# Two merge gates whose weight units are all split in high and low parts

## The chip, the cores and the metric

The kernel runs on the 8 cores of one Trainium2 chip, each core running the same program on its own data. The time is that of the slowest core, in device microseconds. The median of 3 runs before the change is 733.98 us (733.65 to 734.39).

## The reference

One layer of a streaming encoder over 512 prompt rows and 32 sample rows of width 1024, in fp32:

```
x = x + 1/2 * SwiGLU_1(RMSNorm(x))                       # FFN1, 1024 -> 2 x 2816 -> 1024
h = RMSNorm(x);  h @ w_in -> GLA q|k|v|gate|low-rank, SWA q|k|v, merge gates g_A|g_B
o_A = gated linear attention;  o_B = chunked sliding-window attention
m = sigmoid(g_A) * (o_A @ w_branch_gla) + sigmoid(g_B) * (o_B @ w_branch_swa)
x = x + m @ w_out
x = x + 1/2 * SwiGLU_2(RMSNorm(x));  final RMSNorm       # FFN2
```

The merge gates g_A and g_B are two products of h with 1024 x 1024 weights each. They are what the change touches.

## The kernel before

Every core holds up to 512 prompt columns for the parts of the recurrence that need all of the past, and produces 64 prompt rows and 32 sample rows of its own (96 rows, `NO`). FFN1 and the keys and values of GLA run over 512 columns (`full_block`); queries, gates, branches, output projection and FFN2 run for the 96 own rows alone.

**Units.** All weights are loaded as 209 units of 128 x 1024 fp32 (512 KB), in the order of `STEPS`: FFN1 (units 0 to 67), the mixing stage (68 to 142), FFN2 (143 to 208). A 1024-column projection has two blocks q of 512 columns, and each block has four units (parts 0 to 3); GB0.1 is gate B, block 0, part 1. The order of the mixing stage is written out by hand in `mixing_order` (L84 to L117), where units alternate with small steps of the two attentions: LV (levels of the recurrence), AV and OT (window attention), VT (turning values), PS (prefix state), OX (recurrent output). PE runs the steps in this order, and so do ACT and DVE with their shares of each.

**Split and raw units.** Most units are split for PE: ACT copies the unit to a rounded high part `wH` (`split`, L905), then POOL (L591) or DVE (`low`, L1068) subtracts it from the raw unit, which gives the low part `wL`. PE then does three products for each of the two 128-row tiles of a part: high weights with the high and the low part of x, low weights with the high part of x (`own_part`, L632). Some units are used raw instead (`NATIVE_PARTS`, L189): PE multiplies the raw fp32 unit with fp32 x, one matmul for each tile, and neither ACT, POOL nor DVE touches the unit (`native_part`, L648). Before, parts 1 and 3 of SQ, GQ, GR, GA, GB, BS, BG and WO and part 3 of each FFN2 input block are raw.

**Who makes low parts.** `low_on_pool` (L265) gives POOL every unit from 2 on up to BS0.0 (`U_LATE`); behind it DVE makes them. GA1.2 and GA1.3 stand behind BS0.0 in the order.

**Buffers and queues.** There are four `wH`/`wL` pairs, six from BS0.0 on, taken in turn by the units that are split; ACT waits until PE is done with the unit that had the pair before (L896 to L904). The split of a unit is issued on ACT three units ahead of PE, five from BS0.0 on. There are four raw buffers in the first part of the mixing stage. More come free behind AV5, LV3, PS3 and OX3 (`FREED_BY`, L259), up to 15. SP issues all loads in the order of the units (`load`, L544): the load of a unit waits until the unit that had the raw buffer before is done, which is PE's end for a raw unit (L559) and the end of the low part for a split one (L562), or until the attention step in `FREED_BY` is done (L567). A waiting load holds up all loads behind it.

**Inputs of the gates.** At the start of the mixing stage (step NM 1 on DVE, L1148 to L1173) the normed rows `osum` are written as a high and a low part, `hO`, for split units and as fp32, `hO32`, for raw ones. Each holds the half of the rows that its units need.

Of the kernel before, what the change touches and what calls it, by code (L numbers as in the profile page):

```python
# [23 lines left out]
ALU = mybir.AluOpType  # L24
ACT = mybir.ActivationFunctionType
F32 = mybir.dt.float32
# [51 lines left out]
KT_UNIT = UC // BC  # L78
# [107 lines left out]


STEPS, N_UNITS = program_order()
NATIVE_PARTS = {"SQ": (1, 3), "GQ": (1, 3), "GR": (1, 3), "GA": (1, 3), "GB": (1, 3), "BS": (1, 3), "BG": (1, 3), "WO": (1, 3), "F2I": (3,)}  # L189
NATIVE = {units[0] for kind, name, units, b in STEPS if kind in NATIVE_PARTS and name[1] in NATIVE_PARTS[kind]}  # L190
SPLIT_RANK = [sum(v not in NATIVE for v in range(u + 1)) for u in range(N_UNITS)]
PARTED = {kind for kind, name, units, b in STEPS if kind not in ("F1I",) and isinstance(name, tuple)}
# [99 lines left out]
def build(nc, a, outs):  # L292
# [4 lines left out]
    with ExitStack() as ctx:  # L297
        def sem(name):
            return ctx.enter_context(nc.semaphore(name))
# [47 lines left out]
        hO32 = whole.place("hO32", [P, KD // 2, NO])  # L347
# [4 lines left out]
        hO = r.place("hO", [P, KD, 2, NO], F32R)  # L352
# [29 lines left out]
        osum = r.place("osum", [P, KD, NO])  # L382
# [92 lines left out]
        s_hO = sem("s_hO")  # L475
# [25 lines left out]
        def arrived(u):  # L501

            s, _, turn = RAW_SLOT[u]
            return s_raw[s], 16 * turn
# [538 lines left out]
        def _(dve):  # L1043
            links = 0

            def link(ins):

                nonlocal links
                links += 1
                ins.then_inc(s_dve, 1)  # L1050
                dve.wait_ge(s_dve, links)
# [6 lines left out]
            def copy(dst, src):  # L1058
                return dve.tensor_scalar(dst, src, 1.0, None, ALU.mult)  # L1059
# [18 lines left out]
            def add_squares(n, k):  # L1078

                dve.wait_ge(s_sq, KD * n + k + 1)  # L1080
                dve.tensor_tensor(sqsum[:, :], sqsum[:, :], sqs[:, k % 2, :], ALU.add).then_inc(s_acc, 1)
                dve.wait_ge(s_acc, (KD - 1) * n + k)
# [15 lines left out]
            def all_parts(xHL, signal):  # L1098

                link(copy(xHL[:, :, 0], osum[:, :, :]))  # L1100
                dve.tensor_tensor(xHL[:, :, 1], osum[:, :, :], xHL[:, :, 0].bitcast(F32), ALU.subtract
                                  ).then_inc(signal, 1)

            def normed(cols, source):

                n = cols.stop - cols.start
                return dve.tensor_tensor(osum[:, :, cols], xT[:, :, source],
                                         rstd[:, source].unsqueeze(1).broadcast_to([P, KD, n]), ALU.mult)
# [21 lines left out]
            for kind, name, units, b in STEPS:  # L1130
# [14 lines left out]
                if kind == "NM":  # L1145
                    if name == 0:
                        dve.wait_ge(s_rstd, 1)
                    elif name == 1:  # L1148
                        add_squares(1, KD - 1)

                        dve.tensor_copy(xf[:, :, 0:OWN], xT[:, :, PRE:T])
                        dve.tensor_copy(xf[:, :, OWN:NO], xT[:, :, S0:W0]).then_inc(s_xf, 1)

                        for k in (kst_o, kst_s):
                            dve.memset(k[0:SHD, 1, :], 0.0)
                            dve.memset(k[SHD:P, 0, :], 0.0)

                        dve.wait_ge(s_rstd, 2)
                        normed(slice(0, OWN), slice(PRE, T))
                        link(normed(slice(OWN, NO), slice(S0, W0)))  # L1160
                        link(dve.tensor_tensor(osum[:, :, :], osum[:, :, :], vec[:, G_MIX:G_MIX + KD].unsqueeze(2)
                                               .broadcast_to([P, KD, NO]), ALU.mult))
                        for q in range(NB):
                            k = slice(2 * q * KT_UNIT, (2 * q + 1) * KT_UNIT)
                            k32 = slice((2 * q + 1) * KT_UNIT, (2 * q + 2) * KT_UNIT)
                            link(copy(hO[:, k, 0], osum[:, k]))
                            dve.tensor_tensor(hO[:, k, 1], osum[:, k], hO[:, k, 0].bitcast(F32), ALU.subtract)
                            m = dve.tensor_copy(hO32[:, q * KT_UNIT:(q + 1) * KT_UNIT], osum[:, k32])
                        m.then_inc(s_hO, 1)

                        dve.memset(qebo[:, :, OWN:NO], 0.0)
                        dve.memset(qebs[:, :, 0:OWN], 0.0)
                        link(dve.memset(lev[:, 0, :, OWN:NO], MASKED))  # L1173
                    else:
                        dve.wait_ge(s_xsq, NB * (name - 1))
                        dve.tensor_tensor(xsum, xsq[:, 0:1], xsq[:, 1:2], ALU.add).then_inc(s_xsum, 1)
                    if name == 3:
                        dve.wait_ge(s_rstd, 4)
                        dve.wait_ge(s_fin_row, 16)
                        for q in range(NB):  # L1180
                            c = slice(q * BC, (q + 1) * BC)
                            dve.scalar_tensor_tensor(out=xt[:, c], in0=xt[:, c], scalar=rs, in1=fin_row[:, c],
                                                     op0=ALU.mult, op1=ALU.mult).then_inc(s_y, 1)
                    continue
# [41 lines left out]
                elif kind == "XT":  # L1226

                    k = slice(4 * name, 4 * name + 4)
# [10 lines left out]
                elif kind in WINDOWED:  # L1239
# [3 lines left out]
                    if kind == "SK":  # L1243

                        dve.wait_ge(s_mixin, 16 * 4)
                        for g in range(SKV):
                            rows = slice(g * SHD, (g + 1) * SHD)
                            copy(kst_o[rows, g, :], kT[rows, 0:KEYS_O])
                            m = copy(kst_s[rows, g, WIN:KEYS_S], kT[rows, KEYS_O:NWIN])
# [15 lines left out]
                elif kind == "QT":  # L1265
                    q = out[:, 0:4 * NO].rearrange("p (j t) -> p j t", j=4)
# [93 lines left out]
                elif kind == "GP":  # L1360
# [8 lines left out]
                    for c0, c1 in ((0, OWN), (OWN, NO)):  # L1369
                        m = dve.tensor_tensor(kdo[:, :, c0:c1],  # L1370
                                              bo[:, :, c1 - 1:c1].broadcast_to([P, GH, c1 - c0]), bo[:, :, c0:c1],
                                              ALU.subtract)
# [21 lines left out]
                elif kind == "LV":  # L1394
# [9 lines left out]
                    for i, f in enumerate(LEVELS):  # L1404
                        n = level_tokens(f)
                        late = A[0:NO, name, 0:n].rearrange("p (a t f) -> p a t f", t=2, f=f)[:, :, 1, :]
                        m = dve.tensor_tensor(late, late,  # L1407
                                              alev[0:NO, i, 0:n // 2].rearrange("p (a f) -> p a f", f=f), ALU.add)
# [159 lines left out]
```

## Time and profile before

| | |
|---|---|
| median of 3 runs | 733.98 us |
| the profiled execution | 731.63 us, its span 729.8 us |
| slowest and fastest core of it | core 0, 729.8 us; core 5, 724.5 us |
| PE busy | 705.6 us, 97% |
| DVE busy | 410.8 us, 56% |
| ACT busy | 246.6 us, 34% |
| POOL busy | 240.6 us, 33% |
| instructions | 7959 |

The profile is one execution on the slowest core. Times in it are microseconds from the first instruction. FFN1 ends at about 393 us, the mixing stage at about 621, and the rest is FFN2. A row of the timeline gives start, duration, engine, line, operation, the tiles written and read, shapes, how many equal instructions in sequence it stands for, and in brackets the idle time of the engine before it with what ended that. Matmuls overlap in the pipeline, so the length of a step of PE is read from its start to the start of the next step.

### The profile page before, as it was taken

Reading aid. Unit: us, or ns where it says so; the run is one execution under the profiler, and the core shown is the slowest. Engines: PE = TensorE matmul, PEld = TensorE weight load, DVE = VectorE, ACT = ScalarE, POOL = GpSimd, SP = SyncE. Lnnn points to the kernel's source line nnn. Section 1 sums busy time; section 2 is a strip of 40 time slices with the busy share of each in tenths; the row PEclk is TensorE's granted clock in tenths of the full one; section 3 lists DMA queues with packets and bytes.
Section 4 is the critical chain, followed back from the end, with each engine's and each line's share of the span. In section 5 each row is a group of like instructions: output and inputs, shape, how many; then the busy total and the mean of one; then the engine's idle time right before and its main releaser. Section 6 shows DMA issues by size and latency. Waiting matters only on the chain.

```text
span 729.8 us, 7959 instructions; the slowest of 8 cores (724.5 to 729.8 us)
## 1 busy us (share of the span) xinstructions
PE 705.6 (97%) x2993; PEld 514.7 (71%) x2993; DVE 410.8 (56%) x621; ACT 246.6 (34%) x312; POOL 240.6 (33%) x103
## 2 busy tenths in 40 slices
PE   7899999999999999999999998999999999999995
PEld 4688888888888888888888655777766645566663
DVE  4596645546546441121116476787952587798795
ACT  5442222222222213121222234343221334755574
POOL 1356444444544444434443443444332000000000
PEclk9999999999999999999999999999999999999999
DMA  8423332223223223332333345553767399999992
GB/s 273 138 86 116 98 104 88 90 92 108 86 88 112 80 80 104 85 104 79 109 97 120 131 144 161 157 144 87 231 184 222 93 313 326 343 318 341 319 339 97
DMA packets 33078, 114.69 MB, mean 157 GB/s; under 512 B 4352, under 2 KB 4960, under 8 KB 33040
## 3 DMA queue, kind: packets, MB, share of 16 engines
q1 hardware_dynamic: 30752, 110.00, 48.1%
q10 hardware_dynamic: 2288, 4.18, 2.0%
q8 instruction: 24, 0.39, 0.2%
q14 instruction: 14, 0.11, 0.1%
HBM read 112.56 MB, written 1.70 MB: 157 GB/s over the span
## 4 chain that ended last, share of the span: by engine, by line
PE 73%; DMA 13%; DVE 9%; ACT 2%; issue 2%; ACTq 0%; POOL 0%; SPq 0%; DVEq 0%
PE bank L597 71%; DMA raw<-f 10%; DMA raw<-mix 2%; DVE hL L1122 1%; DVE wL L1068 1%; DMA raw<-f1i 1%; DVE A L1407 1%; ACT wH L905 1%; DVE kg L1112 0%; PE bank L825 0%; PE bank L663 0%; DVE osHL L1059 0%; DVE gb L1295 0%; DVE kst_s L1059 0%; POOL wL L591 0%
## 5 line engine op out<-in xcount | busy, mean ns | idle before, releaser
L591 POOL TENSOR_TENSOR wL<-raw,wH 128x1024 fp32r<-128x1024 f32 (+1 forms) x99 | 240.4, 2432 | 313.6 <-ACT wH L905 313.5
L905 ACT ACTIVATE wH<-raw 128x1024 fp32r<-128x1024 f32 (+1 forms) x168 | 174.5, 1045 | 241.0 <-PE bank L597 127.3
L597 PE MATMUL bank<-hH,wH 128*128 128x512 f32 (+1 forms) x472 | 186.3, 398 | 0.3 <-POOL wL L591 0.3
L597 PE MATMUL bank<-hL,wH 128*128 128x512 f32 (+1 forms) x472 | 183.4, 391 | 2.7 <-DVE hL L1122 2.7
L597 PE MATMUL bank<-hH,wL 128*128 128x512 f32 (+1 forms) x472 | 182.0, 391 | 0.0
L597 PEld LDWEIGHTS bank<-hL,wH 128*128 128x128 f32 x472 | 88.4, 188 | 25.0 <-DVE hL L1122 3.5
L597 PEld LDWEIGHTS bank<-hH,wH 128*128 128x128 f32 x472 | 88.6, 188 | 23.3 <-issue 2.5
L597 PEld LDWEIGHTS bank<-hH,wL 128*128 128x128 f32 x472 | 88.5, 188 | 21.0
L1068 DVE TENSOR_TENSOR wL<-raw,wH 128x1024 fp32r<-128x1024 f32 x69 | 82.6, 1223 | 16.5 <-ACT wH L905 15.4
L597 PE MATMUL bank<-wH,hO 128*96 128x512 f32 x204 | 70.6, 427 | 1.1 <-DVE wL L1068 0.5
L597 PE MATMUL bank<-hidH,wH 128*128 128x512 f32 x176 | 69.5, 395 | 0.0
L597 PE MATMUL bank<-hidL,wH 128*128 128x512 f32 x176 | 69.5, 395 | 0.0
L597 PE MATMUL bank<-hidH,wL 128*128 128x512 f32 x176 | 69.5, 395 | 0.0
L1195 DVE TENSOR_TENSOR fp<-bank,rstd 128x512 f32<-128x512 f32 x22 | 15.2, 693 | 90.8 <-PE bank L597 90.7
L1205 DVE SCALAR_TENSOR_TENSOR xT<-bank,xT 128x512 f32<-128x512 f32 x8 | 5.5, 692 | 100.8 <-PE bank L597 100.8
L1199 DVE TENSOR_TENSOR fp<-fs,fp 128x512 f32<-128x512 f32 x22 | 52.4, 2381 | 0.7
L943 ACT ACTIVATE ft<-fg 128x512 f32<-128x512 f32 x22 | 13.9, 632 | 111.2 <-DVE fg L1192 111.1
L597 PEld LDWEIGHTS bank<-wH,hO 128*96 128x96 f32 x204 | 31.9, 162 | 21.7 <-issue 9.2
L597 PE MATMUL bank<-wL,hO 128*96 128x512 f32 x102 | 40.1, 393 | 0.0
L597 PEld LDWEIGHTS bank<-hidH,wH 128*128 128x128 f32 x176 | 33.0, 187 | 8.2
L597 PEld LDWEIGHTS bank<-hidL,wH 128*128 128x128 f32 x176 | 33.0, 187 | 8.0
L597 PEld LDWEIGHTS bank<-hidH,wL 128*128 128x128 f32 x176 | 33.0, 187 | 8.0
(241 smaller groups left out, 691.3 us busy)
## 6 DMA issues: line engine op xcount, KB each, us to landing
raw<-mix SPq DMA_DIRECT2D x75, 512.0 KB, 6.1
raw<-f SPq DMA_DIRECT2D x66, 512.0 KB, 17.7
raw<-f1i SPq DMA_DIRECT2D x44, 512.0 KB, 3.4
raw<-f1o SPq DMA_DIRECT2D x16, 448.0 KB, 3.3
raw<-f1o SPq DMA_DIRECT2D x8, 512.0 KB, 3.5
xT<-x ACTq DMA_DIRECT2D x2, 512.0 KB, 7.3
xT<-x SPq DMA_DIRECT2D x2, 512.0 KB, 11.7
tab<-table ACTq DMA_DIRECT2D x1, 626.5 KB, 7.5
```

What stands on the lines that cost most here:

```text
L591: pool.tensor_tensor(low[:, 0:n], raw[RAW_SLOT[u][0]][:, 0:n], high[:, 0:n].bitcast(F32), ALU.subtract).then_inc(s_low_pool, 1)
L597: return pe.matmul(out, lhsT, rhs, start=start, stop=stop, skip_group_check=True)
L905: act.activation(wH[s][:, 0:n], raw[RAW_SLOT[u][0]][:, 0:n], ACT.Copy).then_inc(s_wH, 1)
L943: act.activation(ft[:, :], fg[:, :], ACT.Tanh, scale=0.5).then_inc(s_tanh, 1)
L1068: dve.tensor_tensor(part[:, 0:n], raw[RAW_SLOT[u][0]][:, 0:n], high[:, 0:n].bitcast(F32), ALU.subtract).then_inc(s_low_dve, 1)
L1122: dve.scalar_tensor_tensor(out=hL[:, k], in0=xT[:, k], scalar=vec[:, G_FFN1 + k:G_FFN1 + k + 1], in1=hH[:, k].bitcast(F32), op0=ALU.mult, ...
L1195: empty(dve.tensor_tensor(fp[:, :], out[:, :], rstd[:, :], ALU.mult), b)
L1199: link(dve.tensor_tensor(fp[:, :], fs[:, :], fp[:, :], ALU.mult))
L1205: empty(dve.scalar_tensor_tensor(out=xT[:, name], in0=out[:, :], scalar=0.25, in1=xT[:, name], op0=ALU.mult, op1=ALU.add), b)
L1407: m = dve.tensor_tensor(late, late, alev[0:NO, i, 0:n // 2].rearrange("p (a f) -> p a f", f=f), ALU.add)
```

## The change

Parts 1 and 3 of the two gates GA and GB leave `NATIVE_PARTS`. These eight units (GB0.1, GB0.3, GB1.1, GB1.3, GA0.1, GA0.3, GA1.1, GA1.3) get a high and a low part like the others. Since they read the high and low parts of all rows, `hO` is filled over all of `osum` by `all_parts` (L1098, one copy and one subtraction over 128 x 768), and `hO32` still gets the halves that SQ, GQ and GR read.

```
-NATIVE_PARTS = {"SQ": (1, 3), "GQ": (1, 3), "GR": (1, 3), "GA": (1, 3), "GB": (1, 3), "BS": (1, 3), "BG": (1, 3), "WO": (1, 3), "F2I": (3,)}
+NATIVE_PARTS = {"SQ": (1, 3), "GQ": (1, 3), "GR": (1, 3), "BS": (1, 3), "BG": (1, 3), "WO": (1, 3), "F2I": (3,)}
...
                         for q in range(NB):
-                            k = slice(2 * q * KT_UNIT, (2 * q + 1) * KT_UNIT)
                             k32 = slice((2 * q + 1) * KT_UNIT, (2 * q + 2) * KT_UNIT)
-                            link(copy(hO[:, k, 0], osum[:, k]))
-                            dve.tensor_tensor(hO[:, k, 1], osum[:, k], hO[:, k, 0].bitcast(F32), ALU.subtract)
-                            m = dve.tensor_copy(hO32[:, q * KT_UNIT:(q + 1) * KT_UNIT], osum[:, k32])
-                        m.then_inc(s_hO, 1)
+                            dve.tensor_copy(hO32[:, q * KT_UNIT:(q + 1) * KT_UNIT], osum[:, k32])
+                        all_parts(hO, s_hO)
```

## Rows read from the trace of the kernel before

**Rows 1.** The page: bytes moved in the span's 40 equal slices.
```profile
GB/s 273 138 86 116 98 104 88 90 92 108 86 88 112 80 80 104 85 104 79 109 97 120 131 144 161 157 144 87 231 184 222 93 313 326 343 318 341 319 339 97
```
**Rows 2.** Stretches, core 0: length, busy PE, PEld, DVE, ACT, POOL (instructions), clock, DMA share, GB/s.
```profile
526.40:568.10 41.70, 41.38 (x184) 29.43 (x185) 16.41 (x44) 9.07 (x13) 11.97 (x5) 1.00 0.64 189
568.10:577.90 9.80, 9.63 (x42) 5.91 (x41) 6.91 (x13) 4.85 (x5) 0.00 (x0) 1.00 0.01 2
577.90:718.30 140.40, 135.65 (x528) 80.55 (x527) 111.01 (x146) 78.90 (x91) 0.00 (x0) 1.00 0.97 317
```
**Rows 3.** Waits of the load queue from 500 us: total, times, longest.
```profile
SPq L568 <- DVE state_o L1321: 16.2, 1, 16.2
```
**Rows 4.** Timeline of DVE, core 0, around PS3.
```profile
574.77 1.23 DVE L1068 TENSOR_TENSOR wL<-raw,wH 128x1024 fp32r<-128x1024 f32 x1
577.41 0.42 DVE L1321 COPY state_o<-bank 128x256 f32<-128x256 f32 x1 [1.41 <-PE bank L597]
```
**Rows 5.** Timeline of PE, core 0: step LV2.
```profile
526.41 1.22 PE L597 MATMUL bank<-lev 128*96 128x32 f32 x12 [1.10 <-DVE vtmp L1262]
```
**Rows 6.** Cores: us from first to last instruction, mean granted clock.
```profile
core 0: 729.8 us, clock 0.999
...
core 4: 729.1 us, clock 0.998
```
**Rows 7.** Timeline of PE, core 0: GB0.1, AV5, GB0.2, OT5, and GA1.2.
```profile
508.45 1.88 PE L597 MATMUL bank<-raw,hO 128*96 128x512 f32 x4
510.17 0.33 PE L597 MATMUL bank<-cvc,pts 128*128 128x64 f32 x2
...
512.56 0.68 PE L597 MATMUL bank<-wH,hO 128*96 128x512 f32 x2
...
514.01 0.27 PE L843 MATMUL bank<-tab,otok 128*128 128x128 f32 x1
...
573.81 0.71 PE L597 MATMUL bank<-wH,hO 128*96 128x512 f32 x2 [0.17 <-DVE wL L1068]
```
**Rows 8.** Groups from 300 us: count, busy us, mean ns, idle before, releasers.
```profile
L905 ACT ACTIVATE wH<-raw 128x1024 fp32r<-128x1024 f32 x104 | 109.0, 1057 | 122.1 <-DMA raw<-mix 60.0 <-DMA raw<-f 35.7 <-PE bank L597 15.0
L591 POOL TENSOR_TENSOR wL<-raw,wH 128x1024 fp32r<-128x1024 f32 x36 | 88.0, 2451 | 122.6 <-ACT wH L905 122.6
```
**Rows 9.** Timeline of POOL, core 0.
```profile
484.11 3.88 POOL L591 TENSOR_TENSOR wL<-raw,wH 128x1024 fp32r<-128x1024 f32 x1 [5.28 <-ACT wH L905]
...
514.91 2.35 POOL L591 TENSOR_TENSOR wL<-raw,wH 128x1024 fp32r<-128x1024 f32 x1 [5.41 <-ACT wH L905]
```
**Rows 10.** Timeline of DVE, core 0, start of the mixing stage.
```profile
397.48 0.26 DVE L1059 TENSOR_SCALAR hO<-osum 128x192 fp32r<-128x192 f32 x1
397.77 0.36 DVE L1167 TENSOR_TENSOR hO<-osum,hO 128x192 fp32r<-128x192 f32 x1
...
401.60 2.38 DVE L1059 TENSOR_SCALAR kst_s<-kT 64x32 f32<-64x32 f32 x1
```
**Rows 11.** Timeline of DVE, core 4.
```profile
516.96 0.56 DVE L1059 TENSOR_SCALAR osHL<-osum 128x768 fp32r<-128x768 f32 x1
517.56 0.96 DVE L1101 TENSOR_TENSOR osHL<-osum,osHL 128x768 fp32r<-128x768 f32 x1
...
518.96 3.13 DVE L1407 TENSOR_TENSOR A<-A,alev 96x32 f32<-96x32 f32 x6
...
524.67 0.69 DVE L1260 TENSOR_TENSOR vtmp<-bank,rstd 128x512 f32<-128x512 f32 x1 [1.98 <-PE bank L597]
```
**Rows 12.** Waits of PE from 395 to 484 us: total, times, longest.
```profile
PE bank L597 <- POOL wL L591: 0.3, 1, 0.3
```
**Rows 13.** Timeline of DVE, core 0, from LV0 to LV1.
```profile
513.38 1.38 DVE L1407 TENSOR_TENSOR A<-A,alev 96x32 f32<-96x32 f32 x6
...
514.99 2.69 DVE L1059 TENSOR_SCALAR osHL<-osum 128x768 fp32r<-128x768 f32 x1
...
519.12 5.68 DVE L1407 TENSOR_TENSOR A<-A,alev 96x32 f32<-96x32 f32 x6
```

## The prediction

> **What bounds the kernel now.** I read the page's slices first, then the stretches, then the waits of the load queue. The bytes moved per slice [rows 1] are low until half way and about 320 GB/s in the last seven slices: two different limits. The stretches [rows 2] give their border. From 526.4 to 568.1 us PE is busy 41.38 of 41.70 us. From 568.1 to 577.9 us DMA is idle (2 GB/s). From 577.9 to 718.3 us DMA is 97% busy. So the end is a stream of weight loads that runs at full rate for 140 us; changing what PE does beside it changes nothing, changing when it starts moves the end one for one. Its start hangs on one wait [rows 3]: SP stood 16.2 us until L1321 had written `state_o`. That is step PS3, whose evacuation starts at 577.41 us [rows 4]; it frees the raw buffer of unit BG0.0, and every later load is queued behind that one. PS3 comes in PE's order after GA1.2. So the question is: how much earlier does PE reach PS3? Everything between the first changed unit (GB0.1, 508.45 us) and PS3 counts, if PE waits for nobody. PE waits once for 1.10 us there, at 526.41, for DVE [rows 5].
>
> The sum is made against the profiled execution: span 729.8 us, 731.63 us in all. The median of the runs shown, 733.98 us, is 2.35 us above it; I carry the difference over. The slowest cores are core 0 (729.8) and core 4 (729.1) [rows 6], and I follow both, because the first of them may gain without the time gaining.
>
> **The change part by part.**
>
> *PE, removed and added.* A raw unit is 2 fp32 matmuls, four instructions in the trace; GB0.1 runs from 508.45 to the start of the next step at 510.17, 1.72 us [rows 7]. A split unit is six instructions; GB0.2 runs from 512.56 to 514.01, 1.45 us [rows 7]. Each converted unit thus gives PE 0.27 us. Eight give 2.2 us, but not all count. GA1.3 lies behind PS3, beside the DMA stream: 0. GA1.1 is followed by BS0.0 and GA1.2, and at GA1.2 PE already waits 0.17 us for DVE's low part of that unit [rows 7], which itself follows the end of GV7 through ACT and DVE: arriving earlier only lengthens that wait: 0. The other six (GB0.1, GB0.3, GB1.1, GB1.3, GA0.1, GA0.3) give 6 x 0.27 = 1.6 us, where PE is the bound.
>
> *ACT and POOL, added.* Eight high parts of 1.06 us on ACT, and low parts of 2.45 us on POOL [rows 8]. "All on POOL" is not what the code does: `low_on_pool` ends at BS0.0 and GA1.3 stands behind it, so seven go to POOL and GA1.3 to DVE. From 526.4 to 568.1 ACT is busy 9.07 us and POOL 11.97 of 41.7 [rows 2], so both have room. What changes is when they may start. With eight more units in the four part buffers, a unit's slot was last used four units before it, and its split is issued three units ahead: ACT now waits for PE to finish the unit four back, where it mostly waited for a DMA. The tightest case is GV6, whose slot was GV5's. From the end of GV5, ACT 1.06 and POOL 2.45 make 3.5 us and with two hand-overs 3.7; PE meanwhile turns VT4 and runs three split units, 3 x 1.45 = 4.35 for these alone. It fits by 0.6 us at least: 0 lost. If POOL is held up once as in the 3.88 us row [rows 9], 1.4 us longer, the cost is up to 0.8 us.
>
> *Raw buffers.* A converted unit's raw buffer is free when its low part is done, some us before PE is done with it, so SP loads a little earlier. The loads that matter wait for LV3 and PS3 in any case: 0.
>
> *DVE at the start of the mixing stage.* The old code has six small instructions from 397.48 on, a copy of 0.26 us, a subtraction of 0.36 us and a second copy [rows 10], twice over; overlapping, about 1.5 us. The new one has two copies of 192 elements (0.26 at most), one of 768 and one subtraction of 768. These last two stand in the trace for `osHL`: 0.56 us clean on core 4 and, from L1101 there, 0.96 [rows 11]; together 1.9 us. So 0.3 us more on DVE. Behind it are the key copies (L1059 on `kst_s`), the cache outputs that ACT issues, the split of GK1, its low part on POOL, and PE, which waits there already (0.3 us) [rows 12]. Between 0, if a POOL instruction sets the end of the key copies as in the 2.38 us row [rows 10], and 0.3. I take 0.2 lost, on all cores.
>
> *DVE, low part of GA1.3.* 1.23 us, issued behind BS0.2's low part of that length, from 574.77 on. DVE then idles 1.41 us before PS3's evacuation [rows 4]; it fits by 0.2 us: 0 lost, 1.2 at most if its high part is late.
>
> *DVE against POOL.* Here is the large unknown. On core 0 the first subtraction chain on `A` takes 1.38 us, the second, the same six instructions, 5.68 us; the `osHL` copy takes 2.69 us where core 4's took 0.56 [rows 11, 13]. The copy's wait ends as a POOL instruction does [rows 9, 13]: that one ends at 514.91 + 2.35 = 517.26, the copy at 517.68. So a DVE instruction that meets a low part waits for it. On core 0 this made 2.1 + 4.3 = 6.4 us, and thus the 1.10 us PE wait at 526.41. On core 4 one chain was hit (3.13 us) and DVE then still waited 1.98 us for PE [rows 11]. The change adds one low part (GB1.1) to the three in this window and moves all four, since ACT now follows PE there. If DVE meets two or fewer of them, it is done before PE (which arrives 0.54 us earlier than before), and the 1.10 us on core 0 goes as well. If it meets one more than now, up to 2.4 us are added. The Trainium skill (SBUF — State Buffer, section Who interferes with whom) says that a VectorE instruction with two SBUF inputs, or in a two-port mode, and a GpSimd instruction that reads SBUF shut each other out for the whole instruction, whoever starts first. It speaks against putting more work on POOL, and the trace agrees with it: 5.68 against 1.38 us. By it alone each added low part may cost its 2.4 us in a chain like this; by the raw busy shares it costs nothing.
>
> *Sum.* Following the chains in order with the new starts (GB0.2's, GB0.3's and GV4's end release the next split), I find `A` and `osHL` meeting POOL about twice, with margins of 0.1 us. So I take the case in which PE waits for nothing there. Core 0: -1.10 - 1.6 + 0.2 = -2.5, so 727.3. Core 4: -1.6 + 0.2 = -1.4, so 727.7, now the slowest. The span falls from 729.8 to 727.7, by 2.1 us: 733.98 - 2.1 = 731.9 us.
>
> **Rivals.**
>
> *The gain is eaten at LV2.* DVE meets as many low parts as now on core 0, one more on core 4. Core 0: PE's two units before the wait are worth 0.27 only (DVE's chain starts with GB0.1's end), the four after it 1.1: -0.3 - 1.1 + 0.2 = -1.2. Core 4: DVE's reserve of 1.98 us shrinks by 0.54 to 1.4, so 2.4 us more make PE wait 1.0: -1.4 + 1.0 = -0.4, 728.7. The span falls by 1.1: 732.9 us. For it: the present trace of core 0. Against it: the clean core 4.
>
> *Slower: POOL's lows stand in DVE's way at each step.* Place: DVE between LV0 and GV4's evacuation. Price: a fourth low part adds 2.4 us to core 0's chain, which starts 0.27 earlier: PE waits at LV2 until 528.5, +2.1; then -1.1 + 0.2, in all +1.2; with a delay of GV6's low part (0.8) and of PS3's evacuation behind GA1.3's low part (up to 1.2), +1.2 to +3.2, 735.2 to 737.2. It decides once PE's wait at LV2 exceeds 1.10 + 1.4 = 2.5 us on core 0. For it: DVE has two linked chains of six there, each gap of which lets POOL in. Against it: POOL is idle for half of the time.
>
> *Nothing happens:* the stream's start is set by something else (OX3, the loads of the last BS units), and PE's time was never the bound: 734.0 us. Against it: the 16.2 us wait names PS3 alone, and the loads before it all have landed ten us earlier (2 GB/s).
>
> **How the numbers follow.** A measurement of this kernel tells about 0.2% (1.5 us) from no change. The forecast has 0.47; the gain eaten at LV2 0.25; slower through DVE and POOL 0.18; nothing 0.10. Faster by over 0.2% (under 732.5): the forecast and little of the next, 0.47. Slower by over 0.2% (over 735.4): the upper half of the third, 0.12, since +1.2 is still inside. Within: 0.41. Range: below, the forecast with two more collisions avoided and 0.33 us a unit, 730.7; above, the lower third rival, 735.2. The forecast's own range is 731.0 to 732.5.
>
> **What would show it.** ACT's high parts 176 instead of 168, POOL's lows 106 instead of 99, DVE's 70 instead of 69. SP's load of BG0.0 about 2 us earlier relative to the span on each core, and the last load too. PE's wait at LV2 gone (right), 1 us (eaten) or over 2.5 us (slower). The `A` chains 1.4 or 3 to 6 us. No wait of PE for POOL at GV6. If the start of the stream moves and the end doesn't, my reading of the tail is wrong; if PE's time from GB0.1 to GV7 doesn't shrink in a core without a wait, the 0.27 us is wrong.

## The result and the profile after

The changed kernel takes 739.85 us (median of 20 runs, 733.72 to 798.92); the kernel before took 733.88 in the same series (20 runs). The ratio is 1.0069 with a 95% interval of 1.0052 to 1.0085: slower by about 5 us, where 2.1 us of gain were forecast. (Executions in which some cores ran at a lower granted clock are left out of all ratios; the kernel with only GB0.1 split has no ratio for that reason, and its trace and that of the kernel with only `hO` come from such executions, with cores 6 and 7 at the lower clock.)

The profiled execution of the changed kernel is its fastest, 733.72 us with a span of 731.9, so it shows less of the loss than the median. Its busy times: PE 707.3 us, DVE 424.0, ACT 254.4, POOL 255.0. The cores differ, and now it is core 1 that is last, while core 4 of [rows 6] has gained:

```profile
core 1: 731.9 us, clock 0.993
...
core 4: 726.6 us, clock 0.998
```

Core 4 first: stretches, the columns as in [rows 2], from the end of GB1.0 to the start of the load stream, and that stream.

```profile
529.00:566.80 37.80, 37.33 (x172) 28.29 (x171) 15.76 (x37) 12.68 (x15) 21.38 (x9) 1.00 0.64 209
566.80:576.80 10.00, 9.72 (x45) 6.36 (x44) 8.04 (x14) 5.80 (x6) 0.00 (x0) 1.00 0.01 2
576.80:714.80 138.00, 134.91 (x529) 80.86 (x528) 111.37 (x146) 78.84 (x91) 0.00 (x0) 1.00 0.98 323
```

Here the change did what it was forecast to do. The stream starts at 576.8 us (578.5 on core 4 of before), and its last load lands at 714.8 (717.7). POOL has nine low parts in the first stretch, 21.38 us, where core 0 of before had five in a like one [rows 2]; PE is busy all the same. What starts the stream is the same wait as in [rows 3], of the load queue from 500 us:

```profile
SPq L568 <- DVE state_o L1318: 19.5, 1, 19.5
```

Core 1 shows the other half of the cores: 1, 3, 5 and 6 look like this. Stretches, same columns; the last one is its load stream.

```profile
499.00:510.30 11.30, 7.82 (x38) 5.82 (x36) 11.16 (x16) 5.47 (x5) 9.39 (x4) 1.00 0.63 225
510.30:517.10 6.80, 5.99 (x23) 4.77 (x23) 5.25 (x14) 0.52 (x2) 0.00 (x0) 0.50 0.00 0
...
581.70:720.00 138.30, 134.95 (x528) 80.77 (x527) 110.78 (x145) 78.33 (x90) 0.00 (x0) 1.00 0.97 322
```

From 499.0 to 510.3 PE is busy only 7.82 of 11.30 us, DVE 11.16: PE stands and DVE hardly ever does. From 510.3 to 517.1 TensorE's granted clock is 0.50, so 1.2 instead of 2.4 GHz. The stream starts at 581.7, 4.2 us later than on core 1 of before (577.5), and its last load lands 4.2 us later too (720.0 against 715.8). PE's waits there (total, times, longest), for comparison with the one wait in [rows 5]:

```profile
PE bank L793 <- DVE osum L1059: 2.1, 1, 2.1
PE bank L843 <- DVE otok L1345: 1.8, 1, 1.8
PE bank L597 <- DVE pts L1340: 0.3, 1, 0.3
```

Both long waits are for evacuations that DVE does in its order behind step GX (L1377 to L1383 after, L1380 to L1386 before): twelve products on `lev` and five more steps, without a wait between them. Before, no low part fell into GX, on any core. Three of its instructions, core 0 of before (start, duration), and POOL's low parts of GB0.0 and GV3 (one row) and of GB0.2, ahead of GX and behind it:

```profile
498.25 0.35 DVE L1380 TENSOR_TENSOR lev<-lev,kg 128x192 f32<-128x192 f32 x1
...
499.32 0.17 DVE L1382 COPY small<-qeb 128x4 f32<-128x4 f32 x1
...
499.47 0.42 DVE L1384 TENSOR_TENSOR qebo<-qeb,qg 128x256 f32<-128x256 f32 x1
```

```profile
490.64 4.69 POOL L591 TENSOR_TENSOR wL<-raw,wH 128x1024 fp32r<-128x1024 f32 x2 [2.65 <-ACT wH L905]
504.17 2.41 POOL L591 TENSOR_TENSOR wL<-raw,wH 128x1024 fp32r<-128x1024 f32 x1 [8.85 <-ACT wH L905]
```

The same three after, on core 1, with the one ahead of them and the evacuation behind GX:

```profile
498.15 0.35 DVE L1378 TENSOR_TENSOR lev<-lev,qg 128x192 f32<-128x192 f32 x1
498.42 2.54 DVE L1377 TENSOR_TENSOR lev<-lev,kg 128x192 f32<-128x192 f32 x1
...
502.23 2.37 DVE L1379 COPY small<-qeb 128x4 f32<-128x4 f32 x1
...
504.59 2.62 DVE L1381 TENSOR_TENSOR qebo<-qeb,qg 128x256 f32<-128x256 f32 x1
...
508.11 0.42 DVE L1318 COPY state_o<-bank 128x256 f32<-128x256 f32 x1
```

And POOL beside it: the low part of GB0.1, which did not exist before, then GB0.2 and GB0.3 in one row.

```profile
498.33 2.42 POOL L591 TENSOR_TENSOR wL<-raw,wH 128x1024 fp32r<-128x1024 f32 x1 [2.10 <-ACT wH L905]
502.06 4.87 POOL L591 TENSOR_TENSOR wL<-raw,wH 128x1024 fp32r<-128x1024 f32 x2 [1.31 <-ACT wH L905]
```

Each of the three long DVE instructions ends at most 0.3 us after a low part does; these end at 500.75, 504.58 and 506.92. A copy of 4 columns took 2.37 us instead of 0.17. The first hit is new; because of it GX is still running when the next two come, which before found it over (GX ended at 500.56, GB0.2's low part began at 504.17). On cores 0, 2, 4 and 7 GX was hit once (2.55 us on core 0), and GV3 to GV4 took 16.5 us or little more instead of 15.75. There the next low part began in the last 1.2 us of GX or less, and it was POOL that took longer: core 4, where GX ended at 504.14 and its last three steps kept their length (0.41, 0.28, 0.55 us).

```profile
499.00 2.42 POOL L591 TENSOR_TENSOR wL<-raw,wH 128x1024 fp32r<-128x1024 f32 x1 [2.10 <-ACT wH L905]
503.19 3.22 POOL L591 TENSOR_TENSOR wL<-raw,wH 128x1024 fp32r<-128x1024 f32 x1 [1.76 <-ACT wH L905]
```

What PE's waits then cost is more than their length. GB0.1 on PE, core 1, to be held against [rows 7]:

```profile
508.22 0.63 PE L793 MATMUL bank<-tab,vtmp 128*128 128x128 f32 x4 [2.14 <-DVE osum L1059]
...
510.78 0.45 PE L843 MATMUL bank<-tab,otok 128*128 128x128 f32 x1 [1.82 <-DVE otok L1345]
...
513.62 1.20 PE L597 MATMUL bank<-wH,hO 128*96 128x512 f32 x2
...
516.33 0.52 PE L597 MATMUL bank<-cvc,pts 128*128 128x64 f32 x2
```

The unit takes 516.33 - 513.62 = 2.71 us at half clock. On core 4, at full clock, it takes 1.47:

```profile
509.13 0.70 PE L597 MATMUL bank<-wH,hO 128*96 128x512 f32 x2
...
510.60 0.33 PE L597 MATMUL bank<-cvc,pts 128*128 128x64 f32 x2
```

### The profile page after: what moved, and what is told of

Same layout as the page of the kernel before. It is cut to its first block, busy times and chain, and to the rows that moved or that the text cites. A ratio compares the mean times of both kernels' runs of the same rounds, so it can differ in the third digit from the quotient of the medians.

```text
span 731.9 us, 8013 instructions; the slowest of 8 cores (726.6 to 731.9 us)
## 1 busy us (share of the span) xinstructions
PE 707.3 (97%) x3009; PEld 519.2 (71%) x3009; DVE 424.0 (58%) x620; ACT 254.4 (35%) x320; POOL 255.0 (35%) x110
## 4 chain that ended last, share of the span: by engine, by line
PE 76%; DVE 13%; DMA 6%; issue 2%; ACT 1%; ACTq 0%; POOL 0%; SPq 0%; DVEq 0%
PE bank L597 75%; DMA raw<-f 5%; DVE hL L1122 1%; DVE wL L1068 1%; DMA raw<-f1i 1%; DVE small L1343 1%; PE bank L663 1%; DVE small L1333 1%; DVE gb L1292 1%; ACT wH L905 0%; DVE qebo L1381 0%; DVE kg L1112 0%; DVE kst_s L1059 0%; POOL wL L591 0%; DVE kg L1113 0%
## 5 line engine op out<-in xcount | busy, mean ns | idle before, releaser
L591 POOL TENSOR_TENSOR wL<-raw,wH 128x1024 fp32r<-128x1024 f32 (+1 forms) x106 | 254.8, 2409 | 308.9 <-ACT wH L905 308.9
L905 ACT ACTIVATE wH<-raw 128x1024 fp32r<-128x1024 f32 (+1 forms) x176 | 182.7, 1045 | 248.8 <-PE bank L597 151.7
L597 PE MATMUL bank<-wH,hO 128*96 128x512 f32 x236 | 81.6, 427 | 0.4 <-DVE wL L1068 0.2
L1196 DVE TENSOR_TENSOR fp<-fs,fp 128x512 f32<-128x512 f32 x22 | 54.6, 2482 | 0.7
L597 PEld LDWEIGHTS bank<-wH,hO 128*96 128x96 f32 x236 | 37.2, 164 | 23.1 <-issue 8.4
L597 PE MATMUL bank<-wL,hO 128*96 128x512 f32 x118 | 46.9, 397 | 0.0
## 6 DMA issues: line engine op xcount, KB each, us to landing
xT<-x SPq DMA_DIRECT2D x2, 512.0 KB, 11.8
```

The source lines that it names most:

```text
L591: pool.tensor_tensor(low[:, 0:n], raw[RAW_SLOT[u][0]][:, 0:n], high[:, 0:n].bitcast(F32), ALU.subtract).then_inc(s_low_pool, 1)
L597: return pe.matmul(out, lhsT, rhs, start=start, stop=stop, skip_group_check=True)
L905: act.activation(wH[s][:, 0:n], raw[RAW_SLOT[u][0]][:, 0:n], ACT.Copy).then_inc(s_wH, 1)
L1196: link(dve.tensor_tensor(fp[:, :], fs[:, :], fp[:, :], ALU.mult))
```

## The experiments

This table is worked out from the traces of all kernels: the time on PE between the ends of two units, as mean over eight cores (least and most in brackets where they differ by over 0.5 us). The ratio is to the kernel before, on the same chip in the same series; the edits are below.

| kernel | ratio (95%) | GQ0.0 to GK3 | GV3 to GV4 | GV4 to GB1.0 | GB1.0 to BG0.0 |
|---|---|---|---|---|---|
| before | 1 | 8.35 (7.9-9.9) | 15.75 | 5.70 (5.1-6.5) | 66.91 |
| after | 1.0069 (1.0052-1.0085) | 8.90 (7.9-10.6) | 19.69 (16.5-23.0) | 5.52 (5.1-5.7) | 65.91 |
| GB0.1 raw again | 1.0056 (1.0012-1.0099) | 9.89 (8.1-11.3) | 15.44 | 10.30 (9.3-10.5) | 66.18 (65.6-66.7) |
| only GB0.1 split | none | 9.48 (7.9-10.9) | 18.52 (16.0-22.3) | 5.12 | 66.89 |
| only hO | 1.0037 (1.0007-1.0067) | 9.32 (8.1-10.8) | 15.77 | 6.09 (5.1-7.6) | 66.96 |
| after, wait for GX | 0.9947 (0.9924-0.9971) | 9.05 (7.9-11.8) | 15.12 | 5.17 | 65.76 |
| before, wait for GX | 1.0002 (0.9984-1.0019) | 10.96 (8.3-12.8) | 15.74 | 5.60 (5.1-6.4) | 66.89 |
| before, subtractions in GX | 1.0056 (1.0035-1.0077) | 10.01 (7.9-12.6) | 20.35 (15.8-22.6) | 5.98 (5.1-6.4) | 66.90 |
| after, two waits | 0.9917 (0.9888-0.9945) | 6.47 (6.0-7.5) | 15.12 | 5.15 | 65.76 |
| before, two waits | 0.9938 (0.9913-0.9962) | 6.57 (6.0-7.2) | 15.77 | 5.40 (5.1-6.4) | 66.90 |
| before, two waits and hO | 0.9953 (0.9935-0.9970) | 6.56 (5.9-7.2) | 15.75 | 5.60 (5.1-6.3) | 66.89 |
| after, lows on DVE | 1.0045 (1.0017-1.0074) | 9.78 (8.7-10.9) | 17.20 (16.4-17.5) | 5.12 | 65.54 |
| the same, wait at GK3 | 1.0004 (0.9966-1.0041) | 6.55 (6.0-7.6) | 18.21 (16.0-26.8) | 5.11 | 65.55 |
| GB0.1 raw, wait for LV0 | 1.0042 (1.0023-1.0061) | 10.28 (8.9-11.2) | 15.45 | 9.53 (8.4-10.5) | 66.22 |
| GB0.1 raw, wait for LV1 | 0.9979 (0.9963-0.9995) | 9.20 (8.0-11.9) | 15.43 | 5.12 | 65.85 |

Before and after differ by +3.94 us from GV3 to GV4 and by -1.00 us from GB1.0 to BG0.0: the loss and the gain stand in different columns.

**One part of the change at a time.** Three kernels: the changed one with GB0.1 raw again; the one before with GB0.1 alone split (and `hO` over all rows, which that needs); the one before with `hO` over all rows and no unit converted.

```
 NATIVE = {units[0] for ...}
+NATIVE |= {units[0] for kind, name, units, b in STEPS if kind == "GB" and name == (0, 1)}    # changed kernel, GB0.1 raw again
...
+NATIVE -= {units[0] for kind, name, units, b in STEPS if kind == "GB" and name == (0, 1)}    # NATIVE_PARTS of before, hO of after
```

> The changed kernel with GB0.1 alone raw again; the other seven units stay split. Theory: the slowdown is POOL's low part of GB0.1, which falls into DVE's step GX (some 16 instructions with two SBUF inputs one behind the other), makes it 2.5 us late and so brings it under the low parts of GB0.2 and GB0.3 too; PE then waits 2.1 us for osum and 1.8 us for otok, and its clock falls to half for 6.8 us. Then without this one low part the waits and the half clock after 500 us are gone on all cores, and the time is 732 to 734 us. Rival A (four part buffers for twice as many units: ACT waits for PE): seven of eight units still press on the buffers, 738 to 740 us. Rival B (the longer filling of hO): unchanged by this, 738 to 740 us.

> The kernel before with one unit converted, GB0.1, and hO filled over all rows as the change needs; seven units stay raw. Theory (POOL's low part of GB0.1 falls into GX on DVE): GX is 2.5 us late as in the changed kernel, and where the next low part (GB0.2's) comes soon enough it is hit again; PE waits 1 to 4 us, some cores show the half clock, 735 to 739 us. With GB0.3 raw there is one low part less in the row, so the smaller end is likelier. Rival A (part buffers): one unit more in them costs nothing, 733.5 to 734. Rival B (hO): as the run that changes hO alone.

> The kernel before with hO filled over all rows (one copy and one subtraction of 768 elements in place of the halves) and no unit converted. Theory: 0 to 0.3 us more on DVE at 398 us, 733.9 to 734.2 us, the same within what can be measured. Rival B (the filling of hO is what costs): 737 us or more.

With GB0.1 alone split most of the loss from GV3 to GV4 is there, 18.52 us on the mean (19.69 in the changed kernel), up to 22.3, with half clock from 510.5 to 512.1 us on in cores 0, 2 and 4: one low part, in the wrong place, is enough. That the opposite kernel, with seven units split and GB0.1 raw, is cured was expected and is wrong: its GX is clean (15.44), but the loss has moved to the next stretch, 10.30 us. Its trace says where. Timeline of DVE, core 1, LV1's chain on `A` (L1405), and of POOL, the low parts of GB1.0 to GV5:

```profile
520.38 9.41 DVE L1405 TENSOR_TENSOR A<-A,alev 96x32 f32<-96x32 f32 x6
```

```profile
519.77 9.47 POOL L592 TENSOR_TENSOR wL<-raw,wH 128x1024 fp32r<-128x1024 f32 x4 [4.47 <-ACT wH L906]
```

The six small additions, 1.38 us in [rows 13], take 9.41: they are linked (each waits for the one ahead), POOL has four low parts in a row, and four steps lose one low part each. This is the worse form of the 5.68 us in [rows 13]. PE then waited 3.0 us once, for `vtmp`, and its clock was at half from 530.2 to 537.0:

```profile
PE bank L598 <- DVE vtmp L1260: 3.0, 1, 3.0
```

```profile
530.20:537.00 6.80, 5.60 (x21) 4.58 (x22) 5.14 (x18) 1.20 (x3) 0.00 (x0) 0.50 0.00 0
```

The reading of the chain is tested further down. The kernel with `hO` alone was 0.37% slower, more than the 0.3 us expected at most; also below.

**POOL behind GX.** The changed kernel, all eight units split, with one wait: the low part of GB0.1 begins when GX has ended.

```
                     high, low = parts(u)
+                    if u == UNITS_OF["GB", 0][1]:
+                        pool.wait_ge(s_gx, 1)
                     pool.wait_ge(s_wH, SPLIT_RANK[u])
```

> The changed kernel, all eight units split, with one wait more: POOL starts GB0.1's low part only when DVE has done the last instruction of GX. GB0.1 is needed by PE some 8 us after that, so the wait holds up nothing but the low parts behind it. Theory: GX runs clean, PE's two waits and the half clock are gone on all cores, and the PE time that the change saves shows: 731 to 733 us, faster than before by 0.1 to 0.4%. Rival A (part buffers): still 738 to 740 us, since the buffers are as tight. Rival C (POOL's lows hit whatever DVE does next, A chains and osHL at LV0 to LV1): 735 to 738 us, with the PE wait at LV2 instead of before OT4.

0.9947: faster than the changed kernel by 1.2% and than the one before by 0.5%. GX is clean, GV3 to GV4 takes 15.1 us on every core, and no half clock follows it. DVE, core 1: a product of GX, its last one, and two evacuations behind it; then POOL's three low parts, the first held by the new wait.

```profile
500.37 0.35 DVE L1379 TENSOR_TENSOR lev<-lev,kg 128x192 f32<-128x192 f32 x1
...
502.66 0.55 DVE L1385 TENSOR_TENSOR kdo<-kdo,kg 128x384 f32<-128x384 f32 x1
...
503.44 0.42 DVE L1320 COPY state_o<-bank 128x256 f32<-128x256 f32 x1
503.90 0.69 DVE L1061 TENSOR_SCALAR go<-bank 96x512 f32<-96x512 f32 x1
```

```profile
503.29 7.25 POOL L593 TENSOR_TENSOR wL<-raw,wH 128x1024 fp32r<-128x1024 f32 x3 [5.12 <-DVE kdo L1385]
```

The two evacuations read a bank of PSUM and run at their usual length beside POOL. So it is not any DVE work that a low part holds.

**Is it the wait, or the conversion?** The same wait in the kernel before, ahead of its first low part of that stage (GB0.2).

```
+                    if u == UNITS_OF["GB", 0][2]:
+                        pool.wait_ge(s_gx, 1)
```

> The kernel before, all eight units raw, with only a wait added on POOL: the low part of GB0.2 starts once GX has ended on VectorE. Theory (GX's collision is what the changed kernel lost, and the conversion is what the version with the wait gains): before, GX ends some 3.6 us ahead of that low part (500.56 against 504.17 on core 0), so the wait changes nothing: ratio 1.000 within 0.002, stretch from GV3 to GV4 on PE 15.7 to 15.8 us on every core. Rival (the wait itself is worth the 0.5% by keeping POOL later from VectorE): ratio 0.995 to 0.997, and the stretch from GV4 to GB1.0 falls to 5.1 us on every core where it was 5.1 to 6.5.

1.0002: as the theory has it. The wait gains nothing by itself.

**The collision without the conversion.** The kernel before with two subtractions more on POOL after GV3's low part, into a part buffer that is free then. A second kernel has copies in their place.

```
+                    if u == UNITS_OF["GV", 3][0]:
+                        spare = parts(UNITS_OF["GB", 0][2])[1]
+                        pool.wait_ge(s_unit, UNITS_OF["GV", 2][0] + 1)
+                        for i in range(2):
+                            pool.tensor_tensor(spare[:, 0:n], high[:, 0:n].bitcast(F32), high[:, 0:n].bitcast(F32),
+                                               ALU.subtract).then_inc(s_spare, 1)
+                            pool.wait_ge(s_spare, i + 1)
...
+                            pool.tensor_copy(spare[:, 0:n], high[:, 0:n].bitcast(F32)).then_inc(s_spare, 1)    # second kernel
```

> The kernel before, all eight units raw, with two subtractions more on POOL right after the low part of GV3, of the same size and kind as a low part, into a part buffer that is free then; nobody waits for them. They take POOL to about 500 us, over GX. Theory (POOL's op and VectorE's two-input op don't run side by side): GX on VectorE gets 2 to 5 us longer, PE waits for VectorE's evacuations behind it, the stretch from GV3 to GV4 takes 16.5 us or more on most cores (15.75 before), 19 to 23 where the granted clock falls, and the kernel is 0.3 to 0.7% slower although no unit was converted and PE does the same work. Rival (the loss came from the conversion itself: PE waiting for low parts, its three passes, or the hO buffer): GX as before, 15.75 us, ratio 1.000 within 0.002.

> The kernel before with two copies more on POOL after the low part of GV3 (128 x 1024, one input each, into a free part buffer) where an earlier run had two subtractions (1.9 and 2.0 us each, two inputs). It asks whether it is POOL's two inputs that hold VectorE, or any op of POOL. If any op of POOL does it: VectorE's first two steps of GX each last as long as the copy beside them. If only a two-input op does: GX's steps keep their 0.28 to 0.35 us beside the copies, and the stretch from GV3 to GV4 stays at 15.75 us on most cores.

The subtractions make the kernel 0.56% slower with PE's work untouched, and GV3 to GV4 takes 20.35 us: nearly the loss of the changed kernel (0.69%). It is POOL's place, not what PE does. GX's first and third steps, core 0, and the two subtractions:

```profile
495.13 1.29 DVE L1388 TENSOR_TENSOR lev<-lev,kg 128x128 f32<-128x128 f32 x1
...
496.55 2.04 DVE L1388 TENSOR_TENSOR lev<-lev,kg 128x192 f32<-128x192 f32 x1
```

```profile
494.38 3.99 POOL L598 TENSOR_TENSOR wL<-wH 128x1024 fp32r<-128x1024 f32 x2
```

With copies, core 0:

```profile
501.08 0.41 DVE L1387 TENSOR_TENSOR lev<-lev,kg 128x128 f32<-128x128 f32 x1
501.42 0.28 DVE L1388 TENSOR_TENSOR lev<-lev,qg 128x128 f32<-128x128 f32 x1
501.62 1.18 DVE L1387 TENSOR_TENSOR lev<-lev,kg 128x192 f32<-128x192 f32 x1
```

```profile
500.32 2.28 POOL L598 CAST wL<-wH 128x1024 fp32r<-128x1024 f32 x2
```

A copy with one input holds DVE as well: the third step lasts 1.18 us instead of 0.35. It only lasts half as long as a subtraction, and GV3 to GV4 stays at 15.8 us on the mean (one run, 738.06 us, so no ratio). So the loss doesn't need the conversion, and POOL doesn't need two inputs to hold DVE; that copies lose time as well is not shown.

**GK3: the same fault, older than the change.** From GQ0.0 to GK3 PE waits about 2 us for a bank that DVE empties late (`junk` in the trace), in both kernels. DVE's copies of `kg` stand ahead of it. The version with the wait for GX, core 1, and the low parts of SQ1.2, GQ0.0 and GK3 in one row:

```profile
432.30 1.29 DVE L1114 COPY kg<-gk 128x64 f32<-128x64 f32 x1
433.51 2.38 DVE L1115 COPY kg<-gk 128x32 f32<-128x32 f32 x1
```

```profile
428.63 7.23 POOL L593 TENSOR_TENSOR wL<-raw,wH 128x1024 fp32r<-128x1024 f32 x3 [7.30 <-ACT wH L907]
```

A second wait puts GK3's low part behind DVE's chain there. It just fits: on core 1 that low part was done 4.9 us before PE first used it with the wait for GX alone, and is done 0.2 us before with both. It was run on top of the first wait, in the kernel before with both waits, and in that one with the `hO` of the change.

```
+                    if u == UNITS_OF["GK", 3][0]:
+                        pool.wait_ge(s_gb, 2)
```

> The version with the wait for GX, plus a second wait on POOL: the low part of GK3 starts once VectorE has done the second of its LA chains (copies of gk, minimum, scan). Theory (the stretch GQ0.0 to GK3, 7.9 to 11.8 us by core, is longer than 7.9 where a low part of POOL holds VectorE's copies and PE waits 2 us or more for the bank of SQ1.3, after which TensorE's granted clock is at half for 3.4 us): 82 to 83 in the order of units falls from a mean of 9.05 to 8.0 us or less, no half clock at 438 us, and the time is 0.5 to 1.0 us below the version with one wait: ratio 0.993 to 0.994. Rival (the wait on that bank has another cause, or the low part of GK3 or its buffer is then late): no change or a loss, 0.995 or more.

> The kernel before, all eight units raw and hO as before, with both waits on POOL. It says what the waits are worth without the conversion. Theory (the conversion is worth some 2 us of PE time, the waits only keep POOL out of VectorE's way): the stretch to GK3 falls from a mean of 8.35 to 7.9 us, all else as before: ratio 0.998 to 1.000, at least 0.4% above the version with both waits and the units converted. Rival (the waits are what makes the version with them fast): ratio 0.995 or less.

> The version with both waits and no unit converted (0.9938), with hO filled over all rows as in the changed kernel and nothing else. It prices the hO part of the change with the collision at GK3 out of the way. Theory (it costs VectorE 0.2 us ahead of the gates; the 0.4% of the earlier run with hO alone came from the stretch to GK3, which differs by up to 2.6 us between runs of one program): ratio 0.993 to 0.995. Rival (hO itself costs 0.4%): 0.997 or more.

On core 1 the second copy of `kg` is back at its length, and PE's wait for the bank (2.2 us on core 1 of before) at 0.4; on the other cores 0.4 to 1.8 us of it are left, on core 3 2.1:

```profile
431.53 0.17 DVE L1117 COPY kg<-gk 128x32 f32<-128x32 f32 x1
```

```profile
PE bank L667 <- DVE junk L1063: 0.4, 2, 0.2
```

GQ0.0 to GK3 falls to 6.5 us on the mean. With both waits and the units split the kernel is 0.83% faster than before, the best of all. I had expected 0.998 to 1.000 for the waits alone; they bring 0.62%. The expectation took 8.35 us of the profiled execution of before for the usual length; the kernel before with only the wait for GX does the same work up to there and took 10.96, with half clock near 440 us in seven cores of eight where that of before has it in one. So that execution was one with few hits. The conversion is what lies between the two: 0.9917 / 0.9938 = 0.9979, some 1.5 us, though the intervals overlap. The kernels with the wait for GX alone give more, 0.9947 / 1.0002 = 0.9945, some 4 us; they ran on different chips, and only three runs stand behind the first. PE's own stretches give 1.8 us (below), so the sign of the conversion is shown and its size is not. `hO` alone: 0.9953 against 0.9938, 0.15% with overlapping intervals, and no stretch of PE differs by more than 0.4 us. Whether it costs 0.2 us or 1 stays open. The 0.37% of the first run with `hO` alone may be the stretch to GK3 too, 9.32 us there; that is not shown.

**The low parts on DVE.** The changed kernel with the eight low parts on DVE; then with the wait at GK3 as well.

```
 def low_on_pool(u):
+    if u in LOWS_ON_DVE:
+        return False
...
+LOWS_ON_DVE = {units[0] for kind, name, units, b in STEPS if kind in ("GA", "GB") and name[1] in (1, 3)}
```

> The changed kernel with the low parts of its eight units on VectorE instead of POOL (1.23 us each, in VectorE's order, three units ahead), no wait added. Theory (POOL's low parts in VectorE's way are the loss, not the conversion): GX runs undisturbed, GV3 to GV4 takes under 16 us on every core and no half clock follows it; VectorE has 9.8 us more work in stretches where it has room: ratio 0.996 to 1.000. Rival (VectorE is the scarce engine whoever does the low parts; in its order it waits for ScalarE's split and its evacuations come late): ratio 1.003 or more, with PE's waits still at VectorE's otok, pts or vtmp.

> The version with the eight low parts on VectorE, plus the wait that puts POOL's low part of GK3 behind VectorE's second LA chain, which alone brought 0.6%. It asks whether VectorE is a good place for the eight low parts once the stretch to GK3 is out of the comparison. If it is: 0.990 to 0.993, as with both waits and the low parts on POOL (0.9917). If VectorE's own time is what they cost (GV3 to GB0.1 is 4.65 us with them there, 3.16 with the low parts on POOL behind GX): 0.994 to 0.997. If the 0.45% of the earlier run has another cause that this wait doesn't touch: 0.998 or more.

1.0045 and 1.0004: the first was expected to be no slower than before and is on the rival's side, and of the second's branches the last came out. GX is free (4.33 us on every core of both). But the low parts take DVE's own time: in the first kernel most kept their 1.23 us, and PE still waited 0.5 to 1.5 us, by core, for `vtmp` behind them. And a low part on DVE is itself an instruction that POOL's low parts hold. Which of the two makes up the 0.45% is not shown. The second kernel, core 4, DVE's low parts of GB0.1 and GB0.3 (1.23 us when alone, [rows 4]), POOL's of GB0.2 and GV4, and the stretch that follows:

```profile
503.55 3.23 DVE L1073 TENSOR_TENSOR wL<-raw,wH 128x1024 fp32r<-128x1024 f32 x1
...
508.91 3.41 DVE L1073 TENSOR_TENSOR wL<-raw,wH 128x1024 fp32r<-128x1024 f32 x1
```

```profile
503.29 2.41 POOL L596 TENSOR_TENSOR wL<-raw,wH 128x1024 fp32r<-128x1024 f32 x1 [5.47 <-ACT wH L910]
508.89 2.35 POOL L596 TENSOR_TENSOR wL<-raw,wH 128x1024 fp32r<-128x1024 f32 x1 [3.19 <-ACT wH L910]
```

```profile
512.20:529.30 17.10, 16.09 (x58) 12.76 (x59) 12.74 (x35) 2.87 (x3) 2.35 (x1) 0.50 0.35 116
```

PE waited 3.3 us for `vtmp` behind it and ran at half clock for 17.1 us. This was one core of eight; from GV3 to GV4 the others took 16.0 to 17.9. Over the runs that the ratio counts, the mean span of a core is 725.6 us against 728.2 for the kernel before in the same series, 2.6 us better; the time, which is that of the slowest core, is not. In five of these nine runs one core, or two, had a mean granted clock of 0.984 to 0.987 and was the slowest. A fault that hits one core in eight costs the whole kernel.

**GB0.1 raw, POOL behind the chain on A.** The kernel that was not cured, with a wait ahead of GB1.0's low part: first for LV0's chain, then for LV1's.

```
+                    if u == UNITS_OF["GB", 1][0]:
+                        pool.wait_ge(s_A, 1)    # second kernel: 2
```

> The version with GB0.1 raw again and the other seven units split (0.6% slower than the kernel before, its stretch from GV4 to GB1.0 on PE 9.3 to 10.5 us), plus one wait on POOL: the low part of GB1.0 starts once the linked A chain of LV0 has ended on VectorE. Theory (there the four steps of the A chain lose one low part each, 1.9 to 2.35 us, and PE stands 3 us at vtmp and then runs at half clock): that stretch falls to 5.1 to 6.5 us on every core, the half clock at 527 us goes, and the time falls by 3 us or more, to a ratio of 0.996 to 1.000. Rival (the loss there came from the turn of the part buffers or from the low parts being late): the low part of GB1.0 comes later still, the stretch stays at 9 us or more, ratio 1.005 or more.

> The version with GB0.1 raw again, and the low part of GB1.0 on POOL behind LV1's A chain (the earlier wait stood on LV0's, which had ended 1.8 us before that low part anyway). Theory (the four low parts GB1.0 to GV5 back to back each hold one step of LV1's linked chain, 9 us in all, and PE's 3.0 us at vtmp and the half clock follow from it): LV1's chain lasts 1.4 us, GV4 to GB1.0 on PE falls from 9.3 to 10.5 us to between 5.1 and 6.5 on every core, no half clock at 527 to 535 us, and the ratio falls from 1.0056 to between 0.995 and 0.999. Rival (the low parts are late, or the turn of the buffers is the cause): the stretch stays at 8 us or more, ratio 1.004 or more.

The first was aimed at the wrong chain: LV0's had ended 1.8 us before that low part anyway, LV1's took over 9 us again, and nothing changed (1.0042). The second is right: LV1's chain takes 1.38 us, GV4 to GB1.0 5.1 us on every core, the half clock there is gone, 0.9979. Core 1, DVE:

```profile
518.61 1.38 DVE L1407 TENSOR_TENSOR A<-A,alev 96x32 f32<-96x32 f32 x6
```

## Why the prediction was wrong, point by point

*The step that failed is "DVE against POOL", in its place and in its price.* It said that DVE holds on a low part, which is right, and looked for it only between LV0 and GV4. The first new low part, GB0.1's, comes before that, at 498.33 us, into GX. The step's own rule gave its time: a split waits for PE to be done with the unit four back in the part buffers. For GB0.1 that is GV2, which PE had ended at 488.9 us on core 1, so nothing held the low part back but ACT's order. I followed the starts of GB0.2, GB0.3 and GV4 and never placed GB0.1's. The Trainium skill's rule (SBUF — State Buffer, section Who interferes with whom) was quoted in that step. It held in the traces here, with 2.37 to 2.62 us in GX for one low part; the sum let it count for nothing.

*The price had a second part that stood nowhere.* I priced a PE wait at its length. On cores 1, 3, 5 and 6 two waits of about 2 us were followed by half clock for 6.8 us, and GV3 to GV4 took some 7 us longer in all.

*The rival "slower: POOL's lows stand in DVE's way"* had the mechanism and the sign; it had the place LV0 to GV4 and at most 3.2 us. In the changed kernel that place was harmless (GV4 to GB1.0 5.1 to 5.7 us). With GB0.1 raw it was the place, at 4.6 us. The chance of 0.12 for slower treated where POOL's work falls as margins of 0.1 us that come out well. In GX, 4.33 us in which DVE works without a break, the new 2.4 us hit on all eight cores. And the dearest case of this rival, 737.2 us, still lies under the measured time.

*What was right.* The bound, in the main: where the load stream starts decides the end; core 1's start and end both move by 4.2 us, core 4's by -1.7 and -2.9. "One for one" was too exact: on core 0 the stream starts 0.7 us later than before and the core ends 1.9 us earlier, and from the write of `state_o` to the end the cores of the two traces take 148.6 to 152.0 us. PE's gain: with GX out of the way GV3 to GV4 gets 0.63 us shorter for two units and GB1.0 to BG0.0 1.15 us, of which 1.08 were forecast for its four; GA1.1 and GA1.3 give nothing, as said. So 1.8 against the 1.6 of the sum. The PE wait at LV2 went as assumed (at most 0.3 us on every core of the changed kernel, where core 0 had 1.10). No PE wait for a low part on POOL, also not at GV6: the room on ACT and POOL was there. The counts, 176, 106 and 70, are as forecast.

*Open:* the price of `hO` (its own instructions on DVE take 1.89 us on core 0 against 1.56 before, the 0.3 us of the sum; what that costs the kernel is not shown), and what decides between one hit on GX and three. GB0.2's low part starts 1.3 us after GB0.1's has ended on core 1, 1.8 us after on core 4, 2.0 on core 0. It follows the landing of GB0.2's load, through its split on ACT; that this half microsecond decides whether DVE or POOL waits was not tested.

## What to carry to other kernels

A free engine is not free if it shares something with the engine that others wait for: place each added instruction in time, the first one too, against the unbroken or linked chains of the other engine, before adding busy shares. Where the added work has slack and the chain has none, order them by a wait, and see what slack is left: 3.8 us for GB0.1 behind GX on core 1, 0.2 us for GK3. Two such waits turned 0.7% slower into 0.8% faster; 0.6% of the 0.8 the kernel before gets from them as well, from the one at GK3, a fault that is older than the change. And price a wait of TensorE with the clock that follows it, on the worst core, not on the mean.

## What the runs showed of the hardware

A POOL instruction with one input holds DVE as well (1.18 us beside a copy, 2.0 beside a subtraction, 2.4 beside a low part), and even a DVE copy of 128x4 elements waits it out (2.37 us). Two DVE instructions that read a bank of PSUM kept their length beside a low part (0.42 and 0.69 us). A linked chain lost one POOL instruction at each of its first four steps while POOL had four in a row: 9.41 us for 1.38. It isn't always DVE that waits: beside the last steps of GX a low part took 3.22 us and DVE kept its length.

TensorE's granted clock fell to 1.2 GHz in the middle of the kernel for 6.8 us after waits of 2.1 and 1.8 us with little between them, and for 17.1 us after one of 3.3. It doesn't always: core 0 of before waited 2.6 us ahead of GK3 and kept 2.4 GHz, core 1 waited 2.2 us and lost it for 3.4.
